# Last products, norm statistics, residual and stores of a two-layer encoder in halves of 512 columns

### Which function is being tuned?

```python
def rms_norm(x, g):
    xf = x.astype(jnp.float32)
    y = xf * lax.rsqrt(jnp.mean(xf * xf, axis=-1, keepdims=True) + EPS)
    return (y * g.astype(jnp.float32)).astype(x.dtype)

def encoder_layer(x, c, ...):
    ...
    h = rms_norm(x, gains[0]) * (1 + sc1) + sh1
    x = x + MACARON_W * ga1 * rms_norm(swiglu(h, w_f1_in, w_f1_out), gains[1])
    h = rms_norm(x, gains[2]) * (1 + sc2) + sh2
    y, rows = token_mixing(h, ..., w_in, w_gate, b_gate, g_gla, w_out)
    x = x + ga2 * rms_norm(y, gains[3])
    h = rms_norm(x, gains[4]) * (1 + sc3) + sh3
    x = x + MACARON_W * ga3 * rms_norm(swiglu(h, w_f2_in, w_f2_out), gains[5])
    return x, rows
```

### What was edited?

The last products of a tile are made left half first, with a signal behind each half. ScalarE squares the left half of y on that signal; the order of gating on VectorE is turned to left, then right. The addition to x, the square of the new x, the normalising, the transposes of a tile and the final store are each done in two halves with their own signals. In the token-mixing block the two copies of the gates out of PSUM move from VectorE to ScalarE, and the split of the next FFN's first weights (`split_first_hi`, `split_first_lo`) moves from ahead of `renorm` to behind the sample tile's normalising. `stat` grows from 24 to 32 columns and `parity` from 2 to 32. Declarations of signals are left out here.

```diff
-        stat = place("stat", [P, 8 * TT])
+        stat = place("stat", [P, 32])
-        parity = place("parity", [P, 2])
+        parity = place("parity", [P, 32])
...
 
         def st(k, n):
 
-            return stat[:, 8 * k + n:8 * k + n + 1]
-
-        LEFT_SUM, RIGHT_SUM, LEFT_MEAN, Y_STD, Y_RSTD, X_SUM, X_STD, X_RSTD = range(8)
+            return stat[:, 10 * k + n:10 * k + n + 1]
+
+        LEFT_SUM, RIGHT_SUM, LEFT_MEAN, Y_STD, Y_RSTD, X_SUM, X_STD, X_RSTD, X_LEFT_SUM, X_LEFT_MEAN = range(10)
 
         block = ctx.enter_context(nc.Block())
 
...
                     hidden_columns(T["w_ffn1_in"], l + 1, 0, 0, 0)
 
             for k, tile in enumerate(TILES):
-                sp.wait_ge(x_ready.sem, x_ready.at(LAST, 2 * TT + k + 1))
                 dst = T["y_prompt"][0, tile * P:(tile + 1) * P, :] if tile < 2 else T["y_sample"].rearrange("b s d -> (b s) d")
-                sp.dma_start(dst, x[:, tile, :]).then_inc(y_stored, 16)
-            sp.wait_ge(y_stored, 16 * TT)
+                for ready, cols in ((x_left_ready, slice(0, 512)), (x_ready, slice(512, 1024))):
+                    sp.wait_ge(ready.sem, ready.at(LAST, 2 * TT + k + 1))
+                    sp.dma_start(dst[:, cols], x[:, tile, cols]).then_inc(y_stored, 16)
+            sp.wait_ge(y_stored, 2 * 16 * TT)
 
 
         @block.gpsimd
...
 
                 def sum_y(nth, k):
 
-                    wait_y(act, l, nth, k)
+                    act.wait_ge(y_left_done.sem, y_left_done.at(l, TT * nth + k + 1))
                     act.activation(square_out[:, 0:512], y_half(TILES[k], 0), ACT.Square, scale=float(D) ** -0.5,
                                    accum_out=st(k, LEFT_SUM)).then_inc(y_left_squared.sem, 1)
-                    act.wait_ge(y_right_gated.sem, y_right_gated.at(l, TT * nth + k + 1))
+                    wait_y(act, l, nth, k)
                     act.activation(square_out[:, 512:1024], y_half(TILES[k], 1), ACT.Square, scale=float(D) ** -0.5,
-                                   accum_out=st(k, RIGHT_SUM))
+                                   accum_out=st(k, RIGHT_SUM)).then_inc(y_right_squared.sem, 1)
                     act.drain()
                     act.wait_ge(y_left_mean.sem, y_left_mean.at(l, TT * nth + k + 1))
                     act.activation(st(k, Y_STD), st(k, RIGHT_SUM), ACT.Sqrt, bias=st(k, LEFT_MEAN)).then_inc(y_std.sem, 1)
 
                 def sum_new_x(nth, k):
 
+                    act.wait_ge(x_left_ready.sem, x_left_ready.at(l, TT * nth + k + 1))
+                    act.activation(square_out[:, 0:512], x[:, TILES[k], 0:512], ACT.Square, scale=float(D) ** -0.5,
+                                   accum_out=st(k, X_LEFT_SUM)).then_inc(x_left_squared.sem, 1)
                     act.wait_ge(x_ready.sem, x_ready.at(l, TT * nth + k + 1))
-                    sum_x(k)
-
-                def renorm(nth):
+                    act.activation(square_out[:, 512:1024], x[:, TILES[k], 512:1024], ACT.Square, scale=float(D) ** -0.5,
+                                   accum_out=st(k, X_SUM))
+                    act.drain()
+                    act.wait_ge(x_left_mean.sem, x_left_mean.at(l, TT * nth + k + 1))
+                    act.activation(st(k, X_STD), st(k, X_SUM), ACT.Sqrt, bias=st(k, X_LEFT_MEAN)).then_inc(x_std.sem, 1)
+
+                def renorm(nth, between=None):
 
                     if nth == 2 and l == LAST:
                         for k in range(TT):
...
                         return
                     sum_y(nth, 0)
                     sum_new_x(nth, 0)
+                    if between is not None:
+                        between()
                     sum_y(nth, 1)
                     sum_y(nth, 2)
                     sum_new_x(nth, 1)
...
                         split_hi(U_WOUT + 2, (U_WOUT + 2) % 2)
 
                 split_hi(U_WOUT + 3, (U_WOUT + 3) % 2)
-
                 act.wait_ge(gla_lo.sem, gla_lo.at(l, HB))
-                split_first_hi(U_F2IN, U_WOUT + 1)
-                renorm(1)
+                for n in range(2):
+                    act.wait_ge(gate_tr.sem, gate_tr.at(l, 2 + n + 1))
+                    if n == 0:
+                        act.wait_ge(gate_spread.sem, gate_spread.at(l, 2))
+                    act.activation(gate_tok[:, n, :], ps[:, 6:8, :].rearrange("p a n -> p (a n)"), ACT.Copy).then_inc(gate_read.sem, 1)
+                renorm(1, lambda: split_first_hi(U_F2IN, U_WOUT + 1))
                 modulate(2)
                 if l < LAST:
                     four_hidden(U_F2IN, KF, 0, lambda: ada(N_GAP2[l]))
...
 
                     tile = TILES[k]
                     gate = gate_tok[:, tile // 2, :]
-                    wait_y(dve, l, nth, k)
-                    dve.tensor_tensor(own_tok[tile][:, 512:1024], y_half(tile, 1), gate[:, 512:1024], ALU.mult).then_inc(y_right_gated.sem, 1)
                     dve.wait_ge(y_left_squared.sem, y_left_squared.at(l, TT * nth + k + 1))
                     dve.tensor_scalar(st(k, LEFT_MEAN), st(k, LEFT_SUM), EPS, None, ALU.add).then_inc(y_left_mean.sem, 1)
                     dve.tensor_tensor(own_tok[tile][:, 0:512], y_half(tile, 0), gate[:, 0:512], ALU.mult)
+                    dve.wait_ge(y_right_squared.sem, y_right_squared.at(l, TT * nth + k + 1))
+                    dve.tensor_tensor(own_tok[tile][:, 512:1024], y_half(tile, 1), gate[:, 512:1024], ALU.mult)
                     dve.wait_ge(y_std.sem, y_std.at(l, TT * nth + k + 1))
                     dve.reciprocal(st(k, Y_RSTD), st(k, Y_STD))
                     dve.drain()
-                    dve.scalar_tensor_tensor(out=x[:, tile, :], in0=own_tok[tile], scalar=st(k, Y_RSTD), in1=x[:, tile, :],
-                                             op0=ALU.mult, op1=ALU.add).then_inc(x_ready.sem, 1)
+                    for ready, cols in ((x_left_ready, slice(0, 512)), (x_ready, slice(512, 1024))):
+                        dve.scalar_tensor_tensor(out=x[:, tile, cols], in0=own_tok[tile][:, cols], scalar=st(k, Y_RSTD),
+                                                 in1=x[:, tile, cols], op0=ALU.mult, op1=ALU.add).then_inc(ready.sem, 1)
 
                 def norm_new_x(nth, k):
 
+                    dve.wait_ge(x_left_squared.sem, x_left_squared.at(l, TT * nth + k + 1))
+                    dve.tensor_scalar(st(k, X_LEFT_MEAN), st(k, X_LEFT_SUM), EPS, None, ALU.add).then_inc(x_left_mean.sem, 1)
                     dve.wait_ge(x_std.sem, x_std.at(l, TT * nth + k + 1))
-                    norm_x(k)
-
-                def renorm(nth):
+                    dve.reciprocal(st(k, X_RSTD), st(k, X_STD))
+                    dve.drain()
+                    tile = TILES[k]
+                    for normed, cols in ((x_left_normed, slice(0, 512)), (x_normed, slice(512, 1024))):
+                        dve.tensor_scalar(own_tok[tile][:, cols], x[:, tile, cols], st(k, X_RSTD), None, ALU.mult).then_inc(normed.sem, 1)
+
+                def renorm(nth, between=None):
 
                     if nth == 2 and l == LAST:
                         for k in range(TT):
...
                         return
                     gate_y(nth, 0)
                     norm_new_x(nth, 0)
+                    if between is not None:
+                        between()
                     gate_y(nth, 1)
                     gate_y(nth, 2)
                     norm_new_x(nth, 1)
...
                 dve.wait_ge(rows_stored.sem, rows_stored.at(l, 10))
                 dve.wait_ge(states_stored.sem, states_stored.at(l, 4))
                 spread_gate(1)
-                read_gate(1, 0)
                 split_lo(U_WOUT + 3, (U_WOUT + 3) % 2)
-                read_gate(1, 1)
-                split_first_lo(U_F2IN)
-                renorm(1)
+                dve.wait_ge(gate_read.sem, gate_read.at(l, 4))
+                renorm(1, lambda: split_first_lo(U_F2IN))
                 scale_half(2, 0)
                 split_all_by_halves(2)
                 if l < LAST:
...
             pe.wait_ge(head_landed.sem, head_landed.at(0, 0))
             pe.matmul(ps[:, 7, 384:408], head, ident[0:24, 0:24], start=True, stop=True).then_inc(head_tr.sem, 1)
 
-            def transpose_samples(banks=SAMPLE_BANKS):
-
-                for f in range(KD):
+            def transpose_samples(banks=SAMPLE_BANKS, chunks=range(KD)):
+
+                for f in chunks:
                     m = pe.transpose(ps[:, banks[f // 4], (f % 4) * P:(f % 4 + 1) * P], own_tok[2][:, f * P:(f + 1) * P], ident[:])
-                m.then_inc(sample_tr.sem, 1)
+                return m
 
             def transpose_prompts(t, chunks):
 
...
             for k, tile in enumerate(TILES):
                 pe.wait_ge(x_normed.sem, x_normed.at(0, k + 1 - TT))
                 if tile == 2:
-                    transpose_samples()
+                    transpose_samples().then_inc(sample_tr.sem, 1)
                 elif tile == 0:
                     transpose_prompts(0, range(KD))
                 else:
...
 
```

(46 more changed lines are left out.)

### What did one profiled run look like?

How to read it: one execution, slowest core, us unless ns; L and a number is a source line. 1 busy time by engine, 2 the same in 40 slices (tenths; PEclk the granted TensorE clock), 3 DMA queues, 4 the chain that set the end, 5 groups by cost and what they waited for, 6 DMA issues and landing times.

```text
span 1652.7 us, 25826 instructions
## 1 busy us (share of the span) xinstructions
PE 1593.0 (96%) x10150; PEld 1450.1 (88%) x10150; DVE 813.3 (49%) x1158; ACT 579.7 (35%) x781; POOL 151.4 (9%) x227
## 2 busy tenths in 40 slices
PE   5999999999999899999999999999999989999998
PEld 3999998879987699998879999987999869999986
DVE  3434442458567643443364344336675775444424
ACT  3322222363454522222262222225535534222222
POOL 5000000010332010000010000000105300000000
PEclk8999999999999999999999999999999999999999
DMA  9677744753346477444557744355534163444432
GB/s 350 191 240 228 229 127 153 226 144 103 103 133 202 130 216 236 124 124 155 189 164 220 241 123 131 124 184 166 166 103 133 60 221 94 121 129 120 139 124 76
DMA packets 252695, 266.01 MB, mean 161 GB/s; under 512 B 11680, under 2 KB 216606, under 8 KB 252611
## 3 DMA queue, kind: packets, MB, share of 16 engines
q1 hardware_dynamic: 230512, 183.52, 37.0%
q0 software_dynamic: 22080, 81.26, 14.3%
q10 hardware_dynamic: 18, 0.04, 0.0%
HBM read 258.70 MB, written 6.09 MB: 160 GB/s over the span
## 4 chain that ended last, share of the span: by engine, by line
PE 85%; DVE 7%; ACT 2%; DMA 2%; issue 1%; DVEq 1%; SPq 1%; ACTq 0%
PE ps L1841 19%; PE ps L1842 19%; PE ps L1843 19%; PE ps L1886 7%; PE ps L1888 7%; PE ps L1890 7%; PE ps L1804 2%; DVE x L1320 1%; DMA w_ada_g<-in_w_ada_dram 1%; DVE w_lo L1234 1%; DMA w_raw<-in_w_ffn_in_dram 1%; SPq L509 1%; ACT square_out L830 1%; PE ps L2155 1%; DMA w_raw<-in_w_in_dram 0%
## 5 line engine op out<-in xcount | busy, mean ns | idle before, releaser
L1841 PE MATMUL ps<-act_hi,w_hi 128*128 128x384 f32 x1696 | 572.5, 338 | 0.0
L1843 PE MATMUL ps<-act_hi,w_lo 128*128 128x384 f32 x1696 | 567.1, 334 | 0.0
L1842 PE MATMUL ps<-act_lo,w_hi 128*128 128x384 f32 x1696 | 566.8, 334 | 0.0
L1234 DVE TENSOR_TENSOR w_lo<-w_raw,w_hi 128x2048 fp32r<-128x2048 f32 x158 | 363.7, 2302 | 236.4 <-ACT w_hi L875 201.3
L1841 PEld LDWEIGHTS ps<-act_hi,w_hi 128*128 128x128 f32 x1696 | 318.4, 188 | 10.3 <-issue 9.9
L875 ACT ACTIVATE w_hi<-w_raw 128x2048 fp32r<-128x2048 f32 x128 | 245.3, 1917 | 227.5 <-PE ps L1890 226.8
L1842 PEld LDWEIGHTS ps<-act_lo,w_hi 128*128 128x128 f32 x1696 | 318.5, 188 | 0.0
L1843 PEld LDWEIGHTS ps<-act_hi,w_lo 128*128 128x128 f32 x1696 | 318.3, 188 | 0.0
L928 ACT ACTIVATE silu_g<-ps 128x384 f32<-128x384 f32 x88 | 43.3, 492 | 547.0 <-PE ps L1843 547.0
L1357 DVE TENSOR_TENSOR hid_f<-silu_g,ps 128x384 f32<-128x384 f32 x88 | 48.8, 554 | 372.7 <-ACT silu_g L928 372.7
L1886 PE MATMUL ps<-w_hi,hid_hi 128*128 128x512 f32 x528 | 163.8, 391 | 0.0
(11 more groups left out here) (390 smaller groups left out, 1439.9 us busy)
## 6 DMA issues: line engine op xcount, KB each, us to landing
w_raw<-in_w_ffn_in_dram SPq DMA_DIRECT2D x176, 512.0 KB, 5.1
w_ada_sb<-in_w_ada_dram POOLq DMA_DIRECT2D x45, 1024.0 KB, 7.1
w_raw<-in_w_ffn_out_dram SPq DMA_DIRECT2D x88, 512.0 KB, 4.1
w_raw<-in_w_in_dram SPq DMA_DIRECT2D x46, 512.0 KB, 4.6
w_ada_g<-in_w_ada_dram POOLq DMA_DIRECT2D x16, 1024.0 KB, 5.8
w_raw<-in_w_out_dram SPq DMA_DIRECT2D x16, 512.0 KB, 5.9
w_ada_g<-in_w_ada_dram SPq DMA_DIRECT2D x5, 1024.0 KB, 11.9
w_ada_s<-in_w_ada_dram POOLq DMA_DIRECT2D x3, 1024.0 KB, 9.7
```

What stands on the lines that cost most here:

```text
L1234: dve.tensor_tensor(w_lo[slot][:], w_raw[slot][:], w_hi[slot][:].bitcast(F32), ALU.subtract).then_inc(lo_ready.sem, 1)
L1841: pe.matmul(out, w, a, start=first, stop=False)
L1842: pe.matmul(out, w, al, start=False, stop=False)
L1843: return pe.matmul(out, wl, a, start=False, stop=last)
```

### How fast was the old version?

| | |
|---|---|
| time, median of 3 runs | 1652.25 us |
| profiled execution: time | 1654.3 us |
| profiled execution: span | 1652.7 us |
| TensorE (PE) busy | 1593.0 us, 96% |
| VectorE (DVE) busy | 813.3 us, 49% |
| ScalarE (ACT) busy | 579.7 us, 35% |
| mean granted TensorE clock | 0.988 |

### What was predicted before the run?

TensorE is busy nearly throughout, so gains come only from its waits at five block junctions and the tail. Terms 4.8 + 8.8 + 1.2 = 14.8 us gave 1637.5 us, range 1631 to 1646.

### Faster or slower?

Change in run time: -0.49%.

The changed kernel took 1646.49 us (median of 7 runs, 1645.09 to 1647.90) beside 1654.05 us for the kernel before (7 runs, 1651.58 to 1658.71): ratio 0.9951, 95% interval 0.9936 to 0.9967. That is 7.6 us less where 14.8 us were forecast, and just above the range's upper end of 1646 us.

What follows compares the result with a forecast made beforehand.

Steps and rivals of the forecast that it cites:

- The alignment shifts constants and small tables and should bring nothing.: Term for the addresses of constants and small tables, moved by the alignment: forecast to bring nothing to the sum of 14.8 us.
- Halves at the three junctions behind an FFN: Three junctions between blocks: chain from finished y to transposes 5.8 us, TensorE waiting some 0.4 us; 1.6 us each, 4.8 us.
- The moved split of the next FFN's first weights and the gate copies on ScalarE: Two mixing junctions: 4.42 us sample wait vanishes, some 2.5 us return before prompt tiles; 4.4 us gained each, 8.8 us.
- The fall of the clock, put down as the way to a slower kernel,: Before prompt transposes: idling drops the clock to 0.50 behind more junctions, small instructions eat halves' gain; near 1657 us; slower 0.04.
- The tail: Kernel's end: last addition's right half done about 0.85 us earlier, remaining store half as large; 1.2 us gained.

Runs made afterwards that it cites:

- run 3: Not a follow-up run: in "the next block's first products run 3 us at 0.50" it is a verb and a duration of 3 us.

### Why was the prediction wrong?

The main cause: two small tables ahead of the hidden tiles (the inner activations of the FFN, stationary operand of its output products) grew, which moved these tiles by 128 bytes against the split weights that TensorE reads beside them, and every FFN output matmul became 2.4% slower. With the tiles put back alone the kernel took 1638.5 us instead of 1646.5 us; with the tiles moved alone, the kernel before took 1660.0 us instead of 1653.2 us. The rest of the change gained 14.7 us, in large part because TensorE's waits for the sample tile fell from 17.7 to 3.8 us (those for the prompt tiles grew from 6.6 to 9.2 us); the shift gave 7 to 8 us of that back, and 7.6 us remained (1654.05 to 1646.49 us).

- **The step that failed: "The alignment shifts constants and small tables and should bring nothing."** The larger tables shift everything placed after them, the stationary operand of the FFN output products included, and this term of the sum was put at nothing without a reason. There are 4 x 396 = 1584 such matmuls. Four stretches of 324 of them took 76.17 us each instead of 74.41 us; by that all 1584 should cost 1584 x 1.76 / 324 = 8.6 us more (an estimate). Between the kernels with and without the shift it is 8.0 us with the change (7.2 us when each is taken beside its own runs of the kernel before) and 6.8 us without it.
- **Halves at the three junctions behind an FFN** (addition, squares, normalising and transposes in two pieces each, where one block hands over to the next) were forecast to gain 1.6 us each, 4.8 us. At the first, the chain from finished y to the transposes fell from 7.66 to 334.20 - 328.12 = 6.08 us (5.8 forecast), TensorE's wait from 2.25 to 0.54 us (0.4 forecast). From finished y to the next block's first product it is 22.5 us before (325.89 to 348.35 us) and 21.1 us after (328.12 to 349.19 us), a gain of 1.4 us. By the same marks the second gained 1.0 us (835.61 to 857.64 us, and 835.34 to 856.40 us) and the third 0.6 us (1133.80 to 1155.83 us, and 1134.68 to 1156.12 us): 3.0 us in all. The mechanism was right; its size was read off the first junction and too large for the others, where TensorE had waited 1.85 us for the sample tile before and not 2.25 us.
- **The moved split of the next FFN's first weights and the gate copies on ScalarE** were forecast to gain, with the halves, 4.4 us at each of the two token-mixing junctions. In layer 0 the 4.42 us wait for the sample tile vanished, and 2.44 us stood ahead of the prompt tiles (2.5 forecast; 0.74 us of it was there before). From the transposes of the gates to the next block's first product it is 29.6 us before (529.61 to 559.23 us) and 24.5 us after (530.93 to 555.41 us): 5.1 us, of which 3.5 us are TensorE's waits (9.08 and 5.57 us in sum) and the rest mostly the clock, below. In layer 1 it is 5.3 us (1337.95 to 1367.77 us, and 1337.51 to 1362.02 us). The forecast was too small by 1.6 us for both.
- **The fall of the clock, put down as the way to a slower kernel,** did not make it slower. Windows of TensorE before the change:

```profile
544.60:547.80 3.20, 2.89 (x11) 0.50 0.00 0
...
1345.00:1376.00 31.00, 22.59 (x144) 0.78 0.13 35
```

  and after:

```profile
556.00:559.00 3.00, 3.00 (x12) 0.50 0.01 4
...
1345.00:1376.00 31.00, 26.56 (x184) 0.89 0.25 68
```

  The columns are the stretch, us, PE busy, granted clock, DMA share and GB/s. In layer 0 the fall moved: before, TensorE ran at 0.50 (1.2 GHz) behind its 4.42 us wait, which is why the sample tile's transposes took 1.97 us; after, these run at 1.00 (2.4 GHz), and the next block's first products run 3 us at 0.50, after waits of 2.44, 0.49 and 2.36 us between short transposes. In layer 1 the mean rose from 0.78 to 0.89 around the junction. Behind the junctions the loss of layer 0 and the gain of layer 1 are of like size: from the next block's first product to its first output product it is 192.7 us before and 194.3 us after in layer 0, and 186.2 and 184.8 us in layer 1.
- **The tail** (the last tile's addition and store in halves), 1.2 us forecast. From the square that waits for the last tile's finished y to the end it is 1652.7 - 1645.80 = 6.9 us before and 1646.3 - 1640.82 = 5.5 us after: 1.4 us.

With the tiles at their old place the sum of 14.8 us was met (14.7 us measured). That is partly luck, as errors offset one another: by the marks above, in the changed kernel, the FFN junctions gave 3.0 us instead of 4.8 us and the mixing ones 10.4 us instead of 8.8 us. With the tiles at their old place the halves without the moved copies and split gave 5.6 us where about 8 were expected, and the moved copies and split without the halves 6.2 us; the sum of the two is 11.8 us. Whether the last 3 us are an effect of both together is not settled, as each ratio is uncertain by some 2 to 3 us. The traces point to the clock: between 100 and 1630 us TensorE ran 20.5 us at 0.50 in the kernel before, 23.9 us with the halves alone, 27.3 us with the moved copies and split alone, and 13.7 us with both. That is one execution of each, and no run separates it.

### What carries over to other kernels?

A change to a buffer's size is a change to the address of everything behind it: when buffers move, compare the start-to-start step of the same matmuls in both traces before reading the waits. For a hot product like this one, try the stationary and the moving operand at the same place over a multiple of 256 bytes: with the stationary one on a multiple and the moving one 128 bytes over it, each matmul took 2.4% longer here. Busy time that grows with the same instructions and no lower clock can point to such a cause; putting one buffer back shows it.

### What did the runs show of the hardware that was not expected?

The step of a 128x512 matmul with its load of 128 columns was 0.227 us when both operands lay alike over a multiple of 256 bytes (both 128 over it, in five kernels, or both on it, in one) and 0.232 us when the stationary one lay on it and the moving one 128 over it (two kernels). In the stretch around 300 us ScalarE and VectorE only make the split weights from the raw ones, so that of the three engines only TensorE reads from both places. Which part of TensorE's work slows was not tried, and the opposite pairing neither. The hidden products that take their first weights, as the stationary operand, from the moved region show the same. The first of each three matmuls of 384 columns in the kernel before:

```profile
348.96 0.34 PE L1841 MATMUL ps<-act_hi,first_hi 128*128 128x384 f32 x1
...
354.17 0.33 PE L1841 MATMUL ps<-act_hi,first_hi 128*128 128x384 f32 x1
```

and after:

```profile
349.80 0.34 PE L1866 MATMUL ps<-act_hi,first_hi 128*128 128x384 f32 x1
...
355.08 0.34 PE L1866 MATMUL ps<-act_hi,first_hi 128*128 128x384 f32 x1
```

In both, ten rounds of three lie between the two lines: 5.21 us before and 5.28 us after, 0.174 and 0.176 us a matmul.

The Trainium skill, "TensorE: Matmul & The Clock Gate", section "Step-by-step: what each phase is for", speaks of two independent read ports, one for the moving operand and one for the weight load. In these runs the step changed with the place of the one operand against the other (0.227 and 0.232 us), so the two reads were not independent in time; that the ports are the reason was not shown.

Cutting the addition to x in halves cost little: it takes 1.41 us in two pieces and 1.28 us in one.
